# Attention values: hi and low parts side by side in one stationary operand, output halves summed behind it

## The diff under test

For each key/value head a block's values are kept as [zeros, hi, low], three slots of 64 columns, in place of zeros on both sides of each part. The two stationary operands are columns 64 to 191 (hi, low), which meet the hi part of the shares, and columns 0 to 127 (zeros, hi), which meet their low part. Each product has all four heads, 512 columns, and the result has hi by hi in partitions 0 to 63 and the sum of the two small products in 64 to 127. ScalarE copies for each parity the half that lies in the other partitions into z, VectorE adds the half that lies in place, then multiplies by the gate as before.

```
-        ("vs", [P, 3, KV, 2, VW], F32R), ("z", ...
+        ("vs", [P, 3, KV, VG * HD], F32R), ("pad5", ...), ("z", ...          # VG = 3
...
+        def cross(u):                                        # ScalarE, first in the iteration
+            act.wait_ge(o_done, u + 1)
+            wait(act, zlo_done, u - 1)
+            for b in range(2):
+                last = nc.scalar.activation(z[b * HD:(b + 1) * HD, u % 2], pairs[(1 - b) * HD:(2 - b) * HD, :, b, :], ACT.Copy)
+            last.then_inc(zhi_done, 1)
...
         def gated(u):                                        # VectorE
...
-            nc.vector.scalar_tensor_tensor(z[:, u % 2], o_ps[:, 0:2 * P].rearrange("p (a t) -> p a t", a=2), 0.5,
-                                           sg[:, m % 2, 2 * g:2 * g + 2, :], ALU.mult, ALU.mult).then_inc(z_done, 1)
+            dve.wait_ge(zhi_done, crossed_until(u))
+            for b in range(2):
+                rows = slice(b * HD, (b + 1) * HD)
+                last = nc.vector.tensor_tensor(z[rows, u % 2], pairs[rows, :, b, :], z[rows, u % 2], ALU.add)
+            last.then_inc(z_done, 1)
+            dve.wait_ge(z_done, summed_until(u))
+            nc.vector.scalar_tensor_tensor(z[:, u % 2], z[:, u % 2], 0.5, sg[:, m % 2, 2 * g:2 * g + 2, :],
+                                           ALU.mult, ALU.mult).then_inc(z_done, 1)
...
         def values(u):                                       # TensorE
...
-            wait(pe, z_done, u)
+            wait(pe, z_done, summed_until(u - 1))
...
-            for slot, kinds in parts:
-                for v_part, p_part in PRODUCTS:
-                    moving = pt[:, u % 2, kinds[p_part], :].rearrange("p (a b t) -> p a b t", a=2, b=2)
-                    for parity in (0, 1):
-                        v = vs[:, slot, g, v_part, HD - parity * HD:HD - parity * HD + 2 * HD]
-                        last = nc.tensor.matmul(o_ps[:, 0:2 * P], v, moving[:, :, parity, :],
-                                                start=(i == 0), stop=(i == 6 * len(parts) - 1))
-                        i += 1
+            for i, (slot, kinds) in enumerate(parts):
+                nc.tensor.matmul(o_ps[:, :], vs[:, slot, g, HD:3 * HD], pt[:, u % 2, kinds[HI], :], start=(i == 0), stop=False)
+                last = nc.tensor.matmul(o_ps[:, :], vs[:, slot, g, 0:2 * HD], pt[:, u % 2, kinds[LO], :],
+                                        start=False, stop=(i == len(parts) - 1))
```

More of the change, by code:

```diff
@@ L59, in build @@
     kt_d = internal("keys_t", [NB, P, KV * 2 * P])
-    vs_d = internal("values_split", [NB, P, KV * 2 * 3 * HD])
+    vs_d = internal("values_split", [NB, P, KV * 3 * HD])
     sg_d = internal("silu_gates_t", [NB, P, KC * P])
@@ L128, in qkv_stage @@
     GROUP = HEADS // KV
-    VW = 3 * HD
+    VG = 3
     TB = 2 * P
@@ L170, in qkv_stage @@
     kt = late[:, 4 * D:5 * D].rearrange("p (g a t) -> p g a t", g=KV, a=2)
-    vs = late[:, 5 * D:5 * D + KV * 2 * VW].rearrange("p (g a d) -> p g a d", g=KV, a=2)
+    vs = late[:, 5 * D:5 * D + KV * VG * HD].rearrange("p (g a d) -> p g a d", g=KV, a=VG)
     trig = squares[:, :].rearrange("p (a n r) -> p a n r", a=4, r=HALF)
@@ L348, in square @@
                     act.wait_ge(consts_set, 5)
-                nc.scalar.activation(vs[:, :, HI, HD:2 * HD].bitcast(F32R),
+                nc.scalar.activation(vs[:, :, 1, :].bitcast(F32R),
                                      proj[:, QK * HD:QKV].rearrange("p (g d) -> p g d", d=HD), ACT.Copy)
@@ L521, in low_v @@
         def low_v(n):
-            nc.vector.tensor_tensor(vs[:, :, LO, HD:2 * HD].bitcast(F32R),
+            nc.vector.tensor_tensor(vs[:, :, 2, :].bitcast(F32R),
                                     proj[:, QK * HD:QKV].rearrange("p (g d) -> p g d", d=HD),
-                                    vs[:, :, HI, HD:2 * HD], ALU.subtract).then_inc(v_lo, 1)
+                                    vs[:, :, 1, :], ALU.subtract).then_inc(v_lo, 1)
         def evict_q(n, r):
@@ L989, in attend_stage @@
         ("pt", [P, 2, 4, GROUP * P], F32R), ("sc", [P, KV, GROUP, P + 1], F32), ("pad3", [P, 4 * KB - KV * GROUP], F32),
-        ("vs", [P, 3, KV, 2, VW], F32R), ("z", [P, 2, 2, P], F32), ("keep_cur", [P, P], F32), ("pad4", [P, P], F32),
+        ("vs", [P, 3, KV, VG * HD], F32R), ("pad5", [P, 3 * KV * (6 - VG) * HD], F32), ("z", [P, 2, 2, P], F32), ("keep_cur", [P, P], F32), ("pad4", [P, P], F32),
         ("sinks", [P, HEADS], F32), ("first", [P, 1], F32), ("half", [P, PER], F32), ("ones", [P, 1], F32), ("mq", [P, PER], F32),
@@ L1003, in attend_stage @@
     s_ps, tr, o_ps, y_ps = (ps[n] for n in ("s_ps", "tr", "o_ps", "y_ps"))
+    pairs = o_ps[:, :].rearrange("p (a b t) -> p a b t", a=2, b=2)
     fold_ps = y_ps[:, :, :].rearrange("p b (h c n) -> p b h c n", h=2, c=GC)
@@ L1024, in chunks_ended, with summed_until, gated_until, crossed_until @@
         return [c for c in range(CHUNKS - KC) if first_slot(c) + HALVES == i]
+    def summed_until(u):
+        return 2 * u + 1
+    def gated_until(u):
+        return 2 * u + 2
+    def crossed_until(u):
+        return 2 * u + 1
+    def split_until(u):
+        return 2 * u + 2
     def exps_until(u):
@@ L1044, in load_v @@
         wait(sp, o_done, KV * (m - 1))
-        sp.dma_start(vs[:, m % 3].rearrange("p g a d -> p (g a d)").bitcast(F32), vs_d[m]).then_inc(v_loaded[m % 3], 16)
+        sp.dma_start(vs[:, m % 3].rearrange("p g d -> p (g d)").bitcast(F32), vs_d[m]).then_inc(v_loaded[m % 3], 16)
     def load_sg(sp, m):
         sp.wait_ge(ga["sg_stored"], 16 * min(m // PER + 2, NSB))
-        wait(sp, z_done, KV * (m - 1))
+        wait(sp, z_done, gated_until(KV * (m - 1) - 1))
         sp.dma_start(sg[:, m % 2].rearrange("p k t -> p (k t)"), sg_d[m]).then_inc(sg_loaded[m % 2], 16)
@@ L1215, in z_hi @@
             s, t = m // PER, m % PER
-            act.wait_ge(z_done, u + 1)
+            act.wait_ge(z_done, gated_until(u))
             wait(act, y_done, KC * (s - 1))
@@ L1247, in scalar @@
         for i in range(LAST + 1):
+            if 0 <= i - BEHIND < UNITS:
+                cross(i - BEHIND)
             if i < UNITS:
@@ L1268, in st_columns @@
     def st_columns(s):
-        return y_ps[:, 0, 0:PER] if s == NSB - 1 else o_ps[:, 2 * P:2 * P + PER]
+        return o_ps[:, 0:PER] if s == NSB - 2 else y_ps[:, 0 if s == NSB - 1 else 1, 0:PER]
     def mean(dve, s):
@@ L1299, in gated @@
             m, g = u // KV, u % KV
-            dve.wait_ge(o_done, u + 1)
             if g == 0:
                 dve.wait_ge(sg_loaded[m % 2], 16 * (m // 2 + 1))
-            wait(dve, zlo_done, u - 1)
-            nc.vector.scalar_tensor_tensor(z[:, u % 2], o_ps[:, 0:2 * P].rearrange("p (a t) -> p a t", a=2), 0.5,
-                                           sg[:, m % 2, 2 * g:2 * g + 2, :], ALU.mult, ALU.mult).then_inc(z_done, 1)
+            dve.wait_ge(zhi_done, crossed_until(u))
[6 more added lines that the diff above has]
+                                           ALU.mult, ALU.mult).then_inc(z_done, 1)
         def z_lo(u):
@@ L1309, in z_lo @@
             s, t = m // PER, m % PER
-            dve.wait_ge(zhi_done, u + 1)
+            dve.wait_ge(zhi_done, split_until(u))
             nc.vector.tensor_tensor(zt[:, s % 2, LO, 2 * g:2 * g + 2, t * P:(t + 1) * P], z[:, u % 2],
@@ L1337, in vector @@
         for i in range(LAST + 1):
[L1338 to L1341, removed]
             if 0 <= i - BEHIND < UNITS:
@@ L1355, in vector @@
                 fold_low(i)
+            s = (i - BEHIND - 1) // LAP - 2
+            if i == LAP * (s + 2) + BEHIND + 1 and s >= 0:
+                mean(dve, s)
         for c in range(CHUNKS - KC, CHUNKS):
@@ L1364, in sum_squares @@
         wait(pe, mq_done, s)
-        pe.wait_ge(z_done, min(LAP * (s + 2) + 2, UNITS))
+        if s < NSB - 2:
+            pe.wait_ge(x1_done, KC * (s + 1))
+        else:
+            pe.wait_ge(z_done, gated_until(UNITS - 1))
         if s == NSB - 1:
@@ L1408, in values @@
             parts = [(m % 3, (CUR_HI, CUR_LO))] + ([((m - 1) % 3, (PREV_HI, PREV_LO))] if m > 0 else [])
-            i = 0
-            for slot, kinds in parts:
-                for v_part, p_part in PRODUCTS:
-                    moving = pt[:, u % 2, kinds[p_part], :].rearrange("p (a b t) -> p a b t", a=2, b=2)
-                    for parity in (0, 1):
-                        v = vs[:, slot, g, v_part, HD - parity * HD:HD - parity * HD + 2 * HD]
-                        last = nc.tensor.matmul(o_ps[:, 0:2 * P], v, moving[:, :, parity, :],
-                                                start=(i == 0), stop=(i == 6 * len(parts) - 1))
-                        i += 1
+            for i, (slot, kinds) in enumerate(parts):
+                nc.tensor.matmul(o_ps[:, :], vs[:, slot, g, HD:3 * HD], pt[:, u % 2, kinds[HI], :], start=(i == 0), stop=False)
+                last = nc.tensor.matmul(o_ps[:, :], vs[:, slot, g, 0:2 * HD], pt[:, u % 2, kinds[LO], :],
```

(7 more changed lines are left out.)

## What the kernel has to compute

```
qb, kb, vb = blocks of 128 queries; for each, the keys and values of its own block and of the one before
scores = einsum("bnqkgd,bnskd->bnkgqs", qb, kb) * 64 ** -0.5      # masked to the last 128 keys
m = maximum(max(scores), sink);  p = exp(scores - m)
probs = p / (sum(p) + exp(sink - m))
o = einsum("bnkgqs,bnskd->bnqkgd", probs, vb)
branch = (o * silu(g)) @ w_out
x = x + gate * branch
```

## Where the time went without the edit

| | before |
|---|---|
| median of 3 runs | 1498.87 us |
| the profiled execution's own time | 1502.12 us |
| its span | 1500.4 us |
| granted TensorE clock, mean | 0.994 |
| TensorE busy in the span | 95% |
| VectorE, ScalarE, GpSimd busy | 57%, 38%, 26% |
| values' products, line 1415 | 744, 101.7 us busy |
| values in DRAM, stores and loads | 16 and 16, 768 KB each |

### Profiler output for the unedited kernel

How to read it: one execution, slowest core, us unless ns; L and a number is a source line. 1 busy time by engine, 2 the same in 40 slices (tenths; PEclk the granted TensorE clock), 3 DMA queues, 4 the chain that set the end, 5 groups by cost and what they waited for, 6 DMA issues and landing times.

```text
span 1500.4 us, 20334 instructions
## 1 busy us (share of the span) xinstructions
PE 1425.4 (95%) x7240; PEld 1206.0 (80%) x7240; DVE 861.9 (57%) x1524; ACT 565.7 (38%) x1398; POOL 388.7 (26%) x551
## 2 busy tenths in 40 slices
PE   1899999999999998899999999999999999999999
PEld 1678877888778887789899898788888888888887
DVE  7777666765444448776666664525555443555522
ACT  2443433433211119876766663322213122221200
POOL 2333333321122214555555454310000100000000
PEclk9999999999999999999999999999999999999999
DMA  8655555534988788767767757731121552112142
GB/s 311 223 178 191 191 193 194 192 123 155 342 335 329 272 325 304 258 214 277 284 245 285 269 211 241 271 98 43 42 77 55 187 180 70 43 42 77 52 152 84
DMA packets 96788, 285.63 MB, mean 190 GB/s; under 512 B 10768, under 2 KB 40496, under 8 KB 87088
## 3 DMA queue, kind: packets, MB, share of 16 engines
q1 hardware_dynamic: 87760, 250.74, 46.7%
q0 software_dynamic: 8928, 33.59, 6.4%
HBM read 196.22 MB, written 88.08 MB: 189 GB/s over the span
## 4 chain that ended last, share of the span: by engine, by line
PE 72%; DMA 9%; DVE 7%; issue 5%; POOL 3%; ACT 3%; SPq 1%; POOLq 0%; DVEq 0%; ACTq 0%
PE po_f_ps L1861 23%; PE po_y_ps L1877 12%; PE at_y_ps L1431 10%; PE ga_g_ps L929 8%; PE qk_proj L663 7%; PE at_o_ps L1415 5%; PE at_s_ps L1386 3%; DMA values_split<-qk_late 3%; DMA ga_ada<-in_ada_w 2%; POOL at_pt L1150 2%; DMA po_xn<-x_mid_t 2%; PE at_tr L1397 1%; DMA ga_raw<-in_attn_w_gate 1%; POOL qk_rq L306 1%; PE qk_tr L679 1%
## 5 line engine op out<-in xcount | busy, mean ns | idle before, releaser
L1861 PE MATMUL po_f_ps<-po_ht,po_w 128*128 128x512 f32 x1536 | 348.9, 389 | 0.0
L1861 PEld LDWEIGHTS po_f_ps<-po_ht,po_w 128*128 128x128 f32 x1536 | 288.1, 188 | 60.1 <-DVE po_ht L1723 0.3
L663 PE MATMUL qk_proj<-qk_w_qkv,qk_ht 128*128 128x512 f32 x1152 | 279.0, 397 | 6.5 <-DVE qk_w_qkv L539 3.7
L663 PEld LDWEIGHTS qk_proj<-qk_w_qkv,qk_ht 128*128 128x128 f32 x1152 | 213.9, 189 | 53.2 <-issue 5.9
L1431 PE MATMUL at_y_ps<-at_zt,at_w 128*128 128x512 f32 x768 | 198.5, 400 | 3.4 <-DVE at_x L1319 3.4
L1877 PE MATMUL po_y_ps<-po_zt,po_w 128*128 128x512 f32 x768 | 174.7, 389 | 0.0
L1877 PEld LDWEIGHTS po_y_ps<-po_zt,po_w 128*128 128x128 f32 x768 | 144.1, 188 | 29.9
L1431 PEld LDWEIGHTS at_y_ps<-at_zt,at_w 128*128 128x128 f32 x768 | 138.6, 190 | 28.5 <-issue 4.2
L1710 DVE TENSOR_TENSOR po_w<-po_raw,po_w 128x1024 fp32r<-128x1024 f32 x48 | 58.8, 1225 | 128.6 <-ACT po_w L1644 128.6
L1150 POOL TENSOR_SCALAR_AFFINE_SELECT at_pt<-at_ph 128x512 fp32r<-128x512 f32 x128 | 79.4, 642 | 164.2 <-ACT at_ph L1211 162.4
L306 POOL TENSOR_TENSOR qk_rq<-qk_mq,qk_half 128x8 f32<-128x8 f32 (+1 forms) x48 | 70.2, 1463 | 177.4 <-DVE qk_mq L485 177.3
(11 more groups left out here) (169 smaller groups left out, 1958.0 us busy)
## 6 DMA issues: line engine op xcount, KB each, us to landing
at_w<-out_weight_split SPq DMA_DIRECT2D x32, 1024.0 KB, 7.5
queries_t<-qk_late SPq DMA_DIRECT2D x16, 1024.0 KB, 4.1
ga_ada<-in_ada_w POOLq DMA_DIRECT2D x64, 256.0 KB, 5.2
at_qt<-queries_t SPq DMA_DIRECT2D x16, 1024.0 KB, 7.8
ht_split<-qk_ht SPq DMA_DIRECT2D x6, 2048.0 KB, 9.6
values_split<-qk_late SPq DMA_DIRECT2D x16, 768.0 KB, 4.3
at_vs<-values_split SPq DMA_DIRECT2D x16, 768.0 KB, 5.0
qk_late<-in_ada_w SPq DMA_DIRECT2D x16, 512.0 KB, 6.0
```

Source lines behind the costliest of these rows:

```text
L663: last = nc.tensor.matmul(proj[:, b * BANK:(b + 1) * BANK], ht[:, s % 2, m, k, t * P:(t + 1) * P], w_qkv[:, w, k, b * BANK:(b + 1) * BANK] ...
L1861: last = nc.tensor.matmul(f_ps[:, bank(j, h), :], w[:, i % 2, a, k, :], ht[:, h, m, k, :], start=(n == 0), stop=(n == 3 * KC - 1))
```

## Timing with the edit

Run time went up by 1.2%.

The kernel after the change takes 1519.67 us (median of 4 runs, 1517.56 to 1520.67), against 1500.48 us for the kernel before in the same comparison: a ratio of 1.012, with a 95% interval of 1.0087 to 1.0153. It is slower by about 1.2%, clear of the noise. The forecast was 1483 us.

A forecast was written before the change was run, and what follows sets the result against it. The prediction took TensorE as the later iterations' bound, ScalarE and VectorE as busiest early. From 1499 us, 31 less, 13 and 1 more, 2 less for DMA gave about 1481; VectorE's tighter order made it 1483, between 1470 and 1497.

The forecast's parts named there:

- VectorE goes from about 3.7 to 4.5 us per iteration, still under TensorE's new 4.95 us, and little is lost.: Later iterations, with output projection: two added sums of about 0.42 us each leave VectorE under TensorE's bound, costing little.
- ScalarE has waited 1.12 us for the next scores just when the copies come, so they fit there.: Later iterations: ScalarE's two added copies, about 0.7 us per unit, fit into its existing 1.12 us wait.
- 31 us less: Values' products on TensorE: 4 of 512 columns for 12 of 256 save 0.65 us in each of about 47 iterations.
- In the early iterations nothing hides them ... 13 us.: Before any output projection: copies and sums add 0.8 us in each of 16 iterations, 13 us in all.
- The end of the stage ... 1 us: End of the attention stage: a longer chain from the last values to the projection adds 1 us.
- the smaller store and loads ... perhaps 2 us: Transfers of the values, where the DMA share is 1.00: smaller store and loads save perhaps 2 us.
- The other side: Later iterations bound by VectorE's order through the chain from o_ps, 5.5 us each; 1510 us in all; slower 0.10.

## Afterwards

### Why the prediction was wrong

The main cause: the change moved the bound of the attention stage from TensorE to VectorE, and VectorE's order grew by much more than the two added sums: two of its other instructions came to wait for GpSimd and nearly doubled, and the sums wait for ScalarE's copies. With the copies and sums left out, the new products alone took 1473.4 us, 27 us less than before; with the old products and the new copies and sums the kernel took 1521.6 us, 1.013 of the kernel before, against 1519.7 us and 1.012 for the whole change. So TensorE's saving was there, and was worth next to nothing behind VectorE. Busy time does not tell this: over the 47 later iterations TensorE was busy for 244.53 us and VectorE for 242.21. It shows in that more work for TensorE cost next to nothing, and shorter instructions of VectorE gained 22 to 34 us. The prediction said 1483 us, between 1470 and 1497.

**The failed step: "VectorE goes from about 3.7 to 4.5 us per iteration, still under TensorE's new 4.95 us, and little is lost."** VectorE went from 3.61 to 5.15 us busy in each of the 47 later iterations, and stood idle for another 0.62 us in each. The view of busy time by stretch, from the first product of the output projection to the last of the values, before and after:

```profile
656.20:916.70 260.50, 260.50 (x1674) 234.07 (x1673) 169.88 (x343) 173.53 (x610) 140.02 (x209) 1.00 0.68 251
```
```profile
660.30:931.60 271.30, 244.53 (x1294) 199.59 (x1295) 242.21 (x437) 212.69 (x701) 148.82 (x207) 0.99 0.61 223
```

The third number behind the length is VectorE: 169.88 and 242.21 us, divided by 47. The two sums, 0.42 us each, were all that the forecast added; the measured addition is 1.54 us. Nearly all of the rest comes from two instructions that the forecast had left at 0.42 us: in the same stretches the gate's multiplication took 0.84 us on average for 0.425 before, and z's low part 0.78 for 0.43. The multiplication of the shares added a little, 0.50 for 0.43. These durations sum to somewhat more than 1.54 us, since neighbouring instructions overlap at their edges and busy time counts that once.

**Why they doubled: they wait for GpSimd.** Both the gate's multiplication (z by the gate) and z's low part (z less its hi part) have two inputs in SBUF, the gate's only since the change. Of VectorE's instructions with two inputs in SBUF all 137 that started with more than 0.1 us of a GpSimd mask or sum of squares still to run ended 0.27 to 0.30 us after it, in the trace after. When GpSimd's masks were cut to one head in four, with VectorE's instructions unchanged, the two fell to 0.43 and 0.51 us and the kernel took 1485.4 us. When the gate alone was made to read PSUM instead of z, it took 0.424 us every time, z's low part stayed at 0.85, and the kernel took 1497.3 us. The Trainium skill, in "SBUF — State Buffer", section "Who interferes with whom", says that a VectorE instruction with two SBUF inputs contends with a GpSimd instruction that reads SBUF, and that one with at most one SBUF input (outside the two-port modes) does not; the traces here agree on both, with 0.77 and 0.42 us for the same gate.

The gate met this because its input moved from PSUM to SBUF. z's low part met it because its place in time moved: in the iteration looked at it started 0.28 us ahead of the masks before the change, and took 0.42 us; after the change it started 0.85 us behind the start of the masks, and took 0.85 us. The second of these masks had itself been held up by VectorE's multiplication of the shares: the pair took 1.42 us, for 1.23 before. The sign of it was there to be read before the change: over its 64 instances z's low part took 417 ns at least, 419 in the median and 891 at most. A maximum of twice the median on fixed shapes says that something stops this instruction now and then, and the forecast never asked what. In the trace before it was the same thing: the instances of over 0.85 us, four of 64, started during a mask and ended 0.28 us after it.

**"ScalarE has waited 1.12 us for the next scores just when the copies come, so they fit there."** The gap was real in the kernel before, but not in an order bounded by VectorE: ScalarE's square of a finished chunk waits for VectorE's residual, the copies stand behind that square, and VectorE's sums behind the copies, which left VectorE idle for up to 0.9 us in every second iteration. With the square moved behind the copies the kernel took 1499.7 us, 20 us less. With this and the gate from PSUM together it took 1482.3 us, and the later iterations were 236.2 us, the same as without any copies and sums. So a VectorE that has the sums to do can stay under TensorE's bound, as the forecast had it, but only without these two waits.

**"31 us less" from the products.** Mis-sized: with the products alone the later iterations gained 24.3 us, 0.52 us in each instead of 0.65. The four products of a unit took 0.91 us from their first weight load to that of the next scores (802.99 to 803.90 us of the trace after), not the forecast's 0.83, and by the same measure the twelve of before took 1.53 (805.75 to 807.28), not 1.61. That is 0.62 us less; no run shows where the other 0.1 us went.

**"In the early iterations nothing hides them ... 13 us."** This was the cost of the copies and sums before the output projection starts. Right in kind, smaller in size: +8.0 us. With the products alone these iterations took 96.5 us, for 96.0 before and 104.0 after, so the copies and sums with their waits are the whole of it.

**"The end of the stage ... 1 us"** was +1.4 us, and **"the smaller store and loads ... perhaps 2 us"** is of the size of the 3.9 us by which the first scores came earlier; ScalarE's wait for the store of the values fell from 7.4 to 0.5 us there. No run isolated these two, and both are small: in the seven traces with the smaller transfers the first scores came anywhere from 553.4 to 559.6 us, for 560.3 before. The terms as forecast (1499 less 31, 13 and 1 more, 2 less) also give 1480 us and not the 1481 that the forecast wrote, which changes nothing.

**The other side.** The forecast named as the strongest way against it VectorE's order as the bound, with later iterations of 5.5 us and 1510 us in all. They were 5.78 us, and the mechanism behind it was only half seen: a chain of dependencies was named, and not the wait for GpSimd. It was held to be improbable (slower had a chance of 0.10), since VectorE's total was taken from durations measured in another order of the work.

### What to carry to other kernels

When an eviction is lengthened to save TensorE's time, add up the engine that does it instruction by instruction in its new order, and ask of each instruction where its inputs lie: one that moves an input from PSUM to SBUF can run alongside GpSimd and take twice its time. Minimum, median and maximum of a fixed shape in the trace before tell which instructions are already stopped at times; a maximum of twice the median is a price that a shift of the schedule can make the usual one. And where two engines hand work to and fro, put what the bounding engine waits for ahead of what the helper has to wait for itself.

### What the runs showed of the hardware

- A VectorE instruction with both inputs in SBUF, 128x256 float32, takes 0.42 us alone. Started while GpSimd runs a mask or a 128x512 sum on SBUF, it ends 0.27 to 0.30 us after GpSimd's instruction, and in the kernel after so took up to 1.05 us (median of the gate 0.77, of z's low part 0.85). The gate with one input in PSUM kept to 0.42 us (at most 0.426) alongside the same masks.
- GpSimd pays as well: the masks of the hi part, 634 ns in the median before, took 792 ns after. All 85 masks of over 0.66 us in the trace after started during a VectorE instruction with two inputs in SBUF, and ended 0.49 to 0.50 us after it; 54 of them met the multiplication of the shares, 14 z's low part and 17 a fold of the pooling layer's weights. The 168 masks that started at no such time took at most 0.637 us.
- A copy or sum over 64 partitions and 256 columns takes about as long as one over 128: 0.378 us for 0.404 on ScalarE (a copy from PSUM, and one from SBUF), 0.422 for 0.425 on VectorE (a sum, and the gate's multiplication). Taking out the bank in two halves of the partitions therefore costs two full instructions on each engine.
